# A gated-merge stage computed with tokens on the output partitions, its blocks turned back by TensorE transposes

## The diff under test

In the merge all 96 steps of a block use `step_r` in place of `step_t`; `step_r` now gets its stationary operands (`h`, `a` or `b`, hi and lo) as arguments. So a merged block comes out with tokens on partitions. The sigmoids and DVE's products keep their sizes; the final addition writes to `y_row`, which lies on `v_att`, in place of `proj`. Then the block is turned: PE makes eight 128x128 transposes of it into `lev` (`y_turn`, behind step 8 of the next block, or of the projection for the last block), and ACT copies `lev` into `proj` (`y_copy`, behind the rounding of step 12). The projection's splits wait for this copy (`y_back`) in place of `y_done`.

```diff
+        y_row = v_att
+        y_turned, y_back = sem("y_turned"), sem("y_back")
 # PE
-            def step_r(n, k, par, kt, last, free, rows_done=None):
+            def step_r(n, k, par, l_hi, l_lo, kt, last, free, rows_done=None):
...
-                    nc.tensor.matmul(o, h_hi[:, kt, tok], w_hi[:, s, :], start=kt == 0, stop=False)
-                    nc.tensor.matmul(o, h_lo[:, kt, tok], w_hi[:, s, :], start=False, stop=False)
-                    m = nc.tensor.matmul(o, h_hi[:, kt, tok], w_lo[:, s, :], start=False, stop=last)
+                    nc.tensor.matmul(o, l_hi[:, kt, tok], w_hi[:, s, :], start=kt == 0, stop=False)
+                    nc.tensor.matmul(o, l_lo[:, kt, tok], w_hi[:, s, :], start=False, stop=False)
+                    m = nc.tensor.matmul(o, l_hi[:, kt, tok], w_lo[:, s, :], start=False, stop=last)
...
+            def y_turn(j):
+                pe.wait_ge(y_done, j + 1)
+                for t in range(TT):
+                    for c in range(GH):
+                        m = nc.tensor.transpose(lev[:, c * SEQ + t * P:c * SEQ + (t + 1) * P],
+                                                y_row[:, t, c * P:(c + 1) * P], ident)
+                m.then_inc(y_turned, 1)
...
             def merge(n, j, side):
...
-                    step_t(n, k, k // KT, h_hi, h_lo, k % KT, k % KT == KT - 1, before[k // KT])
+                    step_r(n, k, k // KT, h_hi, h_lo, k % KT, k % KT == KT - 1, before[k // KT])
+                    if not side and k == 8:
+                        y_turn(j - 1)
...
-                    step_t(n, 2 * KT + k, 0, a_hi, a_lo, k, k == UT - 1, (sig_a_done, j + 1))
+                    step_r(n, 2 * KT + k, 0, a_hi, a_lo, k, k == UT - 1, (sig_a_done, j + 1))
...
-                    step_t(n, 2 * KT + UT + k, 1, b_hi, b_lo, k, k == UT - 1, (sig_b_done, j + 1))
+                    step_r(n, 2 * KT + UT + k, 1, b_hi, b_lo, k, k == UT - 1, (sig_b_done, j + 1))
...
+                        if first and b == 0 and k == 8:
+                            y_turn(NB - 1)
 # ACT
+            def y_copy(j):
+                act.wait_ge(y_turned, j + 1)
+                nc.scalar.activation(flat(j), lev[:, :], ACT.Copy).then_inc(y_back, 1)
...
+                    if not side and k == 12:
+                        y_copy(j - 1)
...
-                            act.wait_ge(y_done, j + 1)
+                            act.wait_ge(y_back, j + 1)
...
+                        if first and b == 0 and k == 12:
+                            y_copy(NB - 1)
 # DVE, add_b
-                nc.vector.tensor_tensor(flat(j), flat(j), sb_flat, ALU.add).then_inc(y_done, 1)
+                nc.vector.tensor_tensor(y_row[:, :, :].rearrange("p t n -> p (t n)"), flat(j), sb_flat, ALU.add).then_inc(y_done, 1)
```

More of the change, by code:

```diff
@@ L474, in hgrn_group @@
                         if b == 2:
-                            step_r(n, kk, b % 2, k, k == KT - 1, free)
+                            step_r(n, kk, b % 2, h_hi, h_lo, k, k == KT - 1, free)
                         else:
@@ L540, in project @@
                             pe.wait_ge(y_lo_done, k // GH + 1)
-                        step_r(n, b * KT + k, b, k, k == KT - 1, before[b], tile0_done)
+                        step_r(n, b * KT + k, b, h_hi, h_lo, k, k == KT - 1, before[b], tile0_done)
+                        if first and b == 0 and k == 8:
+                            y_turn(NB - 1)
             project(count(N_MERGE), [(ya_done, NB), (yb_part, NB)], True)
```

## The computation

```python
D_MODEL = 4096; SEQ = 256
h = rmsnorm(x, norm_gain)
proj = einsum('bsd,dn->bsn', h, w_in)             # qa, ka, va, za, qb, fb, ib, zb, ga, gb
a = window_sink_attention(qa, ka, va, sinks) * silu(za)      # (256, 2048)
b = normed(hgrn2_chunkwise(qb, fb, ib, lb)) * silu(zb)       # (256, 2048)
y = (sigmoid(ga) * einsum('bsc,cd->bsd', a, w_up_attn)
     + sigmoid(gb) * einsum('bsc,cd->bsd', b, w_up_hgrn))    # the merge, (256, 4096)
x = x + einsum('bsd,de->bse', y, w_out)                      # the projection
return rmsnorm(x, final_norm_gain)
```

## Where the time went without the edit

| | |
|---|---|
| timed runs | 2833.18, 2833.30, 2836.78 us; median 2833.3 us |
| span of the profiled execution | 2833.5 us |
| mean granted TensorE clock in it | 0.994 of 2.4 GHz |
| merge stage, first to last L1037 | 1463.0 to 2447.8 us |

### One profiled run, no edit

How to read it: one execution, slowest core, us unless ns; L and a number is a source line. 1 busy time by engine, 2 the same in 40 slices (tenths; PEclk the granted TensorE clock), 3 DMA queues, 4 the chain that set the end, 5 groups by cost and what they waited for, 6 DMA issues and landing times.

```text
span 2833.5 us, 56630 instructions
## 1 busy us (share of the span) xinstructions
PE 2768.9 (98%) x20657; PEld 2658.9 (94%) x20657; DVE 1619.6 (57%) x3055; ACT 1424.1 (50%) x2344; POOL 0.2 (0%) x4
## 2 busy tenths in 40 slices
PE   7999999999999999999999999999999999999997
PEld 7999899899898999999999999999999999988886
DVE  6547666767776765455554545454545444565554
ACT  5546555555564555554544444444444444454454
POOL 0000000000000000000000000000000000000000
PEclk9999999999999999999999999999999999999999
DMA  6665555555555555556556565656565656576665
GB/s 208 183 188 169 157 165 164 159 165 161 165 171 160 171 167 170 160 160 176 172 179 186 179 179 179 182 176 181 178 185 176 183 173 185 181 228 207 216 204 189
DMA packets 258696, 505.42 MB, mean 178 GB/s; under 512 B 15568, under 2 KB 15776, under 8 KB 258080
## 3 DMA queue, kind: packets, MB, share of 16 engines
q1 hardware_dynamic: 258464, 502.05, 59.2%
HBM read 497.80 MB, written 4.19 MB: 177 GB/s over the span
## 4 chain that ended last, share of the span: by engine, by line
PE 92%; DVE 4%; issue 2%; ACT 1%; DMA 0%; SPq 0%; ACTq 0%; DVEq 0%
PE acc L369 23%; PE acc L371 23%; PE acc L370 23%; PE acc L383 6%; PE acc L384 6%; PE acc L385 6%; DVE w_lo L778 1%; PE lev L394 1%; DVE lev_m L849 1%; DVE at_m L856 1%; PE lev L396 0%; ACT w_hi L556 0%; DMA sink<-in_attn_sinks_dram 0%; ACT sq_x L635 0%; PE mis L422 0%
## 5 line engine op out<-in xcount | busy, mean ns | idle before, releaser
L778 DVE TENSOR_TENSOR w_lo<-raw,w_hi 128x512 fp32r<-128x512 f32 x1856 | 1264.5, 689 | 1009.6 <-ACT w_hi L556 1006.7
L556 ACT ACTIVATE w_hi<-raw 128x512 fp32r<-128x512 f32 x1856 | 1150.2, 629 | 1173.4 <-PE acc L371 920.7
L369 PE MATMUL acc<-h_hi,w_hi 128*128 128x256 f32 x4736 | 1359.8, 287 | 26.7 <-DVE w_lo L778 20.4
L371 PE MATMUL acc<-h_hi,w_lo 128*128 128x256 f32 x4736 | 1344.5, 284 | 0.0
L370 PE MATMUL acc<-h_lo,w_hi 128*128 128x256 f32 x4736 | 1344.1, 284 | 0.0
L369 PEld LDWEIGHTS acc<-h_hi,w_hi 128*128 128x128 f32 x4736 | 912.8, 193 | 34.5 <-DVE w_lo L778 30.0
L370 PEld LDWEIGHTS acc<-h_lo,w_hi 128*128 128x128 f32 x4736 | 912.9, 193 | 0.5
L371 PEld LDWEIGHTS acc<-h_hi,w_lo 128*128 128x128 f32 x4736 | 912.5, 193 | 0.0
L383 PE MATMUL acc<-w_hi,h_hi 128*128 128x512 f32 x832 | 327.1, 393 | 2.6 <-DVE w_lo L778 2.6
L385 PE MATMUL acc<-w_lo,h_hi 128*128 128x512 f32 x832 | 324.0, 389 | 0.0
L384 PE MATMUL acc<-w_hi,h_lo 128*128 128x512 f32 x832 | 323.9, 389 | 0.0
(11 more groups left out here) (159 smaller groups left out, 1438.9 us busy)
## 6 DMA issues: line engine op xcount, KB each, us to landing
raw<-in_w_in_dram SPq DMA_DIRECT2D x672, 512.0 KB, 3.7
raw<-in_w_out_dram SPq DMA_DIRECT2D x128, 512.0 KB, 3.7
raw<-in_w_up_attn_dram SPq DMA_DIRECT2D x64, 512.0 KB, 3.6
raw<-in_w_up_hgrn_dram SPq DMA_DIRECT2D x64, 512.0 KB, 3.6
xr<-in_x_dram SPq DMA_DIRECT2D x8, 512.0 KB, 4.5
x_in<-in_x_dram SPq DMA_DIRECT2D x3, 1024.0 KB, 7.9
out_dram<-xr SPq DMA_DIRECT2D x6, 512.0 KB, 4.8
fgain<-in_final_norm_gain_dram SPq DMA_DIRECT2D x8, 256.0 KB, 5.5
```

Of the source, the lines that this page charges most:

```text
L369: nc.tensor.matmul(o, w_hi[:, s, cols], r_hi[:, kt, :], start=first, stop=False)
L371: m = nc.tensor.matmul(o, w_lo[:, s, cols], r_hi[:, kt, :], start=False, stop=last and c % 2 == 1)
L556: nc.scalar.activation(w_hi[:, k % RING, :], raw[:, (k // 2) % RING, k % 2, :], ACT.Copy).then_inc(hi_ready, 1)
L778: nc.vector.tensor_tensor(w_lo[:, k % RING, :], raw[:, (k // 2) % RING, k % 2, :], w_hi[:, k % RING, :].bitcast(F32), ALU.subtract).then_i ...
```

## Expected

PE, busy 98% of the span, was taken as the bound. From 2833.5 us, -61.4 (step), +7.0 (transposes), 0 (waits and copy) and -17.1 (back edges) gave 2762.0 us, range 2757 to 2772.

## On the chip

Change in run time: -2.4%.

The changed kernel takes 2765.9 us in the median of five executions against 2833.2 for the kernel before. One of the five, the profiled one, ran at a mean granted clock of 0.85 and took 2980.2 us; without it the median is 2765.1 and the ratio of the means 0.9757, with a 95% interval of 0.9744 to 0.9771. Timed again as the first experiment it took 2763.5 against 2835.9, 0.9745 (0.9728 to 0.9761). The forecast was 2762.0, with a range of 2757 to 2772, and a gain of 71.5 us; the two intervals hold gains of 65 to 73 and 68 to 77 us. The rows of "after" therefore come from the first experiment's profile, which spans 2761.7 us where the forecast for the span was 2762.0.

A forecast was written before the change was run, and what follows sets the result against it.

The forecast's parts named there:

- The step: All 768 merge steps go from 1.440 to 1.360 us on PE: -61.4 us; doubt beside the attention 0 to 2 us.
- The transposes: 64 on PE, eight per block, at a pace of 0.109 us each: +7.0 us; upper bound 17.4 us.
- The waits and the copy: PE's wait for y_done has 8 us of cover, ACT's copy fits into idle time: 0, bound 0 to 2.4 us.
- The back edges: Six edges of PE's merge loop: a body of some 1,270 instructions gets the short branch, 0 us each: -17.1 us.
- (a): PE's merge back edge stays long: 2766 us if the queue covers most, 2779 if nothing is covered; chance 0.10.
- (c): Columns alone set a merge step's time on PE, 1.44 us in both forms: 2840.5 us, slower; chance 0.02.
- (d): Weights can't come faster in the merge; decides from 1.453 us a step: 2833 us or more; chance 0.01.

The follow-up runs named there:

- the first experiment: The changed kernel timed again with no edit, for a trace at the full clock: 2763.5 us against 2835.9 for the kernel before, ratio 0.9745.
- half-width run: The changed kernel with each merge step's 512 weight columns streamed as two halves of 256, 12 matmuls a step: ratio 1.0033 to the kernel before.
- run with two blocks: The changed kernel with two merge blocks per iteration of PE's loop, two back edges in place of six: 2764.6 us against 2763.5 of the changed kernel.
- run with early transposes: The changed kernel with the loop's seven blocks' transposes behind step 0 in place of step 8: ratio 0.9840 to before, 26.3 us above the changed kernel's 2763.5.

## Afterwards

### Why the prediction was right

**The step, -61.4 us: right.** From the kernel before without edges (967.7) to the changed one without turning (913.9) the seven blocks lose 53.8 us, 7 x 7.68 = 53.76. The inference from the projection's pace held for `w_in`, the two up-projections and `a` and `b` as stationary operands. The half-width run shows that the number of matmuls, each with its load, is the cause. For the first block, beside the attention, the traces hold the answer too: its first matmul before and after, and the second block's first after (before: 1484.52).

```profile
1340.16 0.28 PE L369 MATMUL acc<-h_hi,w_hi 128*128 128x256 f32 x1
...
1339.16 0.40 PE L385 MATMUL acc<-w_hi,h_hi 128*128 128x512 f32 x1
...
1476.40 0.39 PE L385 MATMUL acc<-w_hi,h_hi 128*128 128x512 f32 x1
```

It lasts 144.4 us before and 137.2 after, 7.1 less where 7.7 was put: 0.6 of the 0 to 2 us of doubt came true.

**The transposes, +7.0 us: right.** 0.91 us per block, not 0.87. The choice between the pace (0.109) and the modelled span (272 ns) mattered most; the span would have been wrong by 10 us. The prediction cites the Trainium skill ("TensorE: Matmul & The Clock Gate", Part 4) for transposes not holding the clock up; no fall of the clock is seen here, 1.00 over 968 us with seven groups of eight, each 0.9 us long. Longer groups were not run.

**The waits and the copy, 0: right.** ACT waits 0.35 us for the transposes where "under 0.3" stood, the copy takes 1.03 us and ends 2.2 us after step 8, where 2.1 stood. With the cover gone the same wait costs 26 us.

**The back edges, -17.1 us: right, for the reason given.** The edges' price is measured (984.8 - 967.7), and the reason by the run with two blocks: the same step with a body of 2536 instructions has the long branch. The rival (a) was no case in the changed kernel; its lower price (0.6 us an edge) is about what that run shows (0.7), so the 2779 at its other end was too careful. By the records of PE's queue between two branches, bodies of 834 and 1267 have the short branch, and bodies of 1716, 2403, 2419, 2532 and 3136 (HGRN's loop) the long one, so the limit lies between 1267 and 1716. The prediction said that the branches agree with the 2048 instructions that the Trainium skill gives ("Runtime: NRT & Kernel Launch", Instruction fetch mechanics). By themselves they do not: 1716 is below that figure and long. Why the limit lies where it does was not measured.

**The sum.** The profiled spans differ by 71.8 us, forecast 71.5. In detail the merge's seven blocks lose 64.5, forecast 7 x (7.68 - 0.87) + 17.1 = 64.8, and the first block 7.1. The last block's transposes cost 0.9, and the merge starts 1.0 us sooner, which no term of the sum covers. So the agreement of the sum to 0.3 us is in part luck: the 1.0 us hide the 0.6 and 0.3 by which the first block and the transposes came out dearer.

**The rivals (c) and (d) fell** with the pace of 1.36 us and the 192 GB/s that the merge now moves. The mechanism of (c) is real only in the half-width run, where the step takes 1.44 us and the turning is paid for: 1.0033, on the slower side. By the formula that (c) takes from the Trainium skill ("TensorE: Matmul & The Clock Gate", Part 2, Back-to-back issue gap) the whole difference would be 11.5 us and not 11.7 (768 x 15 ns); measured are 60.9 (53.8 and 7.1).

### What to carry to other kernels

Where PE is the bound and the columns are given, count matmuls: two forms of a product that stream the same columns differ by a fixed price per matmul and its load (here 13.3 ns, 80 ns a step, 61 us in all), and a form that needs a cheap turn afterwards can still win. Price an added PE operation by the distance of starts in a stream, not by its modelled span. Look at the back edges of loops on every engine: a gap that the trace puts down to another engine's instruction which was done long before can be the engine's own branch, and then shortening or writing out the body removes it.

### What was not expected of the hardware

On PE a long back edge shows as a branch record of 3.8 us or more (against 0.2). On ACT it does not: the HGRN loop's branch is recorded with some 50 ns, and the time appears only as 4.9 us of "issue" ahead of the next instruction. So the branch records alone missed half of what the early loops cost, and the expected gain of 10 to 14 us came only when HGRN's loop was written out on all three engines (15.2 us). A gap on PE costs more than its length: in the run with early transposes 1.2 us on average per gap of 2.8, by the clock that falls behind five of the seven.
